# Two attention steps one chunk apart: transposes moved behind the scores, copies reordered

**Profile.** The page is one execution under the profiler, slowest core; times in us unless marked ns, Lnnn a source line. Parts: engine busy times, 40 slices in busy tenths (PEclk is TensorE's granted clock), DMA queues, the critical chain, the costliest instruction groups (busy, mean ns, idle before and its releaser), DMA issues.

```text
span 2642.5 us, 35484 instructions
## 1 busy us (share of the span) xinstructions
PE 2614.9 (99%) x13776; PEld 2231.0 (84%) x13776; DVE 1842.8 (70%) x2522; ACT 1376.3 (52%) x2012; POOL 77.0 (3%) x134
## 2 busy tenths in 40 slices
PE   8999999999999999999999999999999999999998
PEld 7888878888888888888888888888888888888886
DVE  7876788887888776655665566676565667765665
ACT  5137766654444654455445545544554565445543
POOL 0000000000000000000000000100010001000000
PEclk9999999999999999999999999999999999999999
DMA  9985577788989586655565565565446646654463
GB/s 388 409 332 174 168 257 270 274 295 310 330 320 340 199 299 208 199 191 182 193 200 191 182 207 179 176 207 185 166 141 195 231 162 192 217 184 165 144 222 128
DMA packets 164567, 595.33 MB, mean 225 GB/s; under 512 B 19360, under 2 KB 20416, under 8 KB 163888
## 3 DMA queue, kind: packets, MB, share of 16 engines
q1 hardware_dynamic: 158544, 574.00, 62.8%
q0 software_dynamic: 5856, 19.06, 2.4%
HBM read 584.53 MB, written 3.21 MB: 222 GB/s over the span
## 4 chain that ended last, share of the span: by engine, by line
PE 87%; DVE 6%; ACT 3%; DMA 2%; issue 2%; SPq 0%; DVEq 0%; ACTq 0%
PE bank L834 26%; PE bank L876 25%; PE bank L888 13%; PE bank L839 13%; DVE both_w L1692 2%; PE bank L851 1%; PE bank L817 1%; DMA raw<-in_w_x 1%; PE pX L982 1%; PE pS L922 1%; ACT both_w L1241 1%; DVE XC L2199 1%; DMA raw<-in_w_vw 1%; PE pS L851 1%; PE pX L851 1%
## 5 line engine op out<-in xcount | busy, mean ns | idle before, releaser
L1692 DVE TENSOR_TENSOR both_w<-raw,both_w 128x1024 fp32r<-128x1024 f32 x848 | 1023.5, 1217 | 521.1 <-ACT both_w L1241 517.2
L1241 ACT ACTIVATE both_w<-raw 128x1024 fp32r<-128x1024 f32 x848 | 881.3, 1050 | 629.1 <-PE bank L839 353.8
L876 PE MATMUL bank<-H,both_w 128*128 128x512 f32 x3232 | 776.0, 391 | 0.2 <-DVE XC L2199 0.2
L876 PEld LDWEIGHTS bank<-H,both_w 128*128 128x128 f32 x3232 | 593.1, 188 | 116.3 <-issue 1.3
L888 PE MATMUL bank<-H,both_w 128*128 128x256 f32 x3232 | 437.9, 285 | 0.9 <-DVE both_w L1692 0.9
L888 PEld LDWEIGHTS bank<-H,both_w 128*128 128x128 f32 x3232 | 419.9, 191 | 20.2 <-DVE both_w L1692 1.6
L834 PE MATMUL bank<-both_w,H 128*128 128x512 f32 x1152 | 290.4, 394 | 6.4 <-ACT both_w L1241 6.4
L834 PEld LDWEIGHTS bank<-both_w,H 128*128 128x128 f32 x1152 | 216.1, 189 | 51.9 <-ACT both_w L1241 6.4
L834 PE MATMUL bank<-both_w,F 128*128 128x512 f32 x1024 | 253.0, 389 | 0.0
L1744 DVE SCALAR_TENSOR_TENSOR raw<-raw,CR 128x1024 f32<-128x1024 f32 x192 | 232.4, 1219 | 16.7 <-DMA raw<-in_ada 16.0
L834 PEld LDWEIGHTS bank<-both_w,F 128*128 128x128 f32 x1024 | 192.1, 188 | 40.0
(11 more groups left out here) (330 smaller groups left out, 2359.0 us busy)
## 6 DMA issues: line engine op xcount, KB each, us to landing
raw<-in_w_in SPq DMA_DIRECT2D x296, 512.0 KB, 3.4
raw<-in_w_ff SPq DMA_DIRECT2D x256, 512.0 KB, 4.1
raw<-in_ada SPq DMA_DIRECT2D x192, 512.0 KB, 5.7
raw<-in_w_out SPq DMA_DIRECT2D x96, 512.0 KB, 4.6
raw<-in_w_sig SPq DMA_DIRECT2D x64, 512.0 KB, 4.8
raw<-in_w_vw SPq DMA_DIRECT2D x48, 512.0 KB, 4.1
raw<-in_w_x SPq DMA_DIRECT2D x32, 512.0 KB, 14.9
raw<-in_w_lru_out SPq DMA_DIRECT2D x32, 512.0 KB, 5.1
```

Of the source, the lines that this page charges most:

```text
L876: ins = pe.matmul(out[i].rearrange("p (a s) -> p a s", a=2), whi[:, s, at_:at_ + 128], both[:, :, kt, :], start=(c == 0 and k == 0), stop= ...
L1241: act.activation(whi[:, s, 0:el.n], raw[el.slot][:, 0:el.n], ACT.Copy).then_inc(s_hi, 1)
L1692: dve.tensor_tensor(wlo[:, s, 0:n], raw[el.slot][:, 0:n], v32(whi[:, s, 0:n]), ALU.subtract).then_inc(s_lo, 1)
```

**Starting point.**

| what | before |
|---|---|
| median of 3 runs | 2644.55 us (2644.29 to 2646.25) |
| profiled execution, its time | 2644.5 us |
| profiled execution, its span | 2642.5 us |
| TensorE (PE) busy | 2614.9 us, 99% of the span |
| VectorE (DVE) busy | 1842.8 us, 70% |
| ScalarE (ACT) busy | 1376.3 us, 52% |
| granted TensorE clock, mean | 0.999 |
| chain that ended last: PE, DVE, ACT | 87%, 6%, 3% |

**Task.**

```python
logits = jnp.einsum("bnqkgd,bnskd->bnkgqs", q, kb, ...) * (HEAD_DIM ** -0.5)
logits = jnp.where(valid[None, :, None, None], logits + bias[None, None], NEG_INF)
m = jnp.maximum(jnp.max(logits, axis=-1, keepdims=True), sink)
e = jnp.exp(logits - m)
p = e / (jnp.sum(e, axis=-1, keepdims=True) + jnp.exp(sink - m))
o = jnp.einsum("bnkgqs,bnskd->bnqkgd", p.astype(vb.dtype), vb)
```

**Patch.** On TensorE, the transposes of a round come one tick, and so one chunk of weights, behind the round's products and scores. Ahead of them TensorE now also waits until the bank of the products with the values has been copied out ("O"). On ScalarE, the copy of the outputs (AT) no longer waits for the transposes, and the copy of the turned weights (PT) moves from the round's second tick to its fifth, behind both exponentials and ahead of the weighing.

```diff
         def turn_both(b):
 
             clear("T")
+            clear("O")
             pe.wait_ge(s_pw, 2 * b + 2)
...
                     scores_both(advance)
+                yield
                 if 0 <= advance - 1 < NB:
                     turn_both(advance - 1)
-                yield from ticks(6)
+                yield from ticks(5)
...
                 if advance >= 2:
                     b = advance - 2
                     act.wait_ge(s_pv, 2 * b + 2)
-                    if b < NB - 1:
-                        act.wait_ge(s_tr, 2 * b + 4)
                     act.activation(AT[:, b, :]..., mirrored(pO[:, 0:256]...), ACT.Copy).then_inc(s_o, 2)
+                yield
+                for t in range(2):
+                    if advance < NB:
+                        exps(2 * advance + t, 2 * advance + t, 128 * (t + 1), True)
+                    yield
                 if 0 <= advance - 1 < NB:
                     b = advance - 1
                     act.wait_ge(s_tr, 2 * b + 2)
...
                     act.activation(PT[:, 0, :, :], pT[:, :]..., ACT.Copy)
                     act.activation(PT[:, 1, 0:2, :], pO[:, 256:512]..., ACT.Copy).then_inc(s_pt, 2)
-                yield
-                for t in range(2):
-                    if advance < NB:
-                        exps(2 * advance + t, 2 * advance + t, 128 * (t + 1), True)
-                    yield
                 for t in range(2):
                     if advance < NB:
                         weigh(2 * advance + t, 2 * advance + t, 128 * (t + 1))
```

**After the run.** Run time stayed within half a per cent, up by 0.14%.

| what | before | after |
|---|---|---|
| median of 20 runs | 2646.11 us (2644.28 to 2646.56) | 2649.51 us (2648.36 to 2651.54) |
| profiled execution, its time | 2644.5 us | 2649.49 us |
| profiled execution, its span | 2642.5 us | 2647.5 us |
| TensorE busy | 2614.9 us | 2616.9 us |

The kernel became slower by 3.4 us between the medians: the ratio is 1.0014, with an interval of 1.0008 to 1.002. The profiled execution of before was one of the shorter ones of its kernel, so the two traces stand 5.0 us apart. Nearly all of that arises in the stretch that the change touches: the last products with the values start at 631.91 us before and at 636.65 us after, 4.74 us later; the remainder of the program takes 2010.6 us before and 2010.9 us after.

What follows compares the result with a forecast made beforehand. TensorE was taken to bound the kernel where the change acts. The sum 2644.5 - 6.2 (old waits) + 3.4 (interruptions) + 6.9 (unit ends) + 3 (late copies) gave about 2651.5 us; predicted 2651, range 2646.5 to 2655.5.

Steps and rivals of the forecast that it cites:

- TensorE's old waits for the weighing: TensorE, 305 to 640 us: transposes wait for the weighing on ScalarE; one chunk more takes away about 6.2 us.
- the new wait stands behind a unit's end: Transposes wait for ScalarE's output copy, held behind the evacuation where a unit closes: four rounds, 6.9 us in all.
- ScalarE's late copies: At the start of the attention, ScalarE sometimes runs late with the output copy, so waits partly return: 3 us.
- A second interruption: TensorE leaves the large products a second time in each of 16 rounds: about 0.21 us each, 3.4 us added.
- the case within 0.2%: Whole kernel: time changes by no more than 0.2%, chance 0.32.

**Why the prediction was right in its direction and too high in its size.**

The main cause of the loss is TensorE's new wait for the output copy. Six of the sixteen rounds meet it, 8.7 us in the trace. With the transposes moved by one chunk but without this wait (and with ScalarE's order of before), the kernel took 2638.97 us against 2645.97 before and 2649.51 with the whole change; the last products with the values then start at 626.77 us in place of 636.65. So the wait costs 9.9 us, more than its idle time, and the move by itself gains 5.1 us in the traces. In the medians it gains 7.0 us: the profiled execution of before was 1.5 us under the median of its kernel, the other 0.4 us over its own. With all of the change kept and only the transposes one chunk later again, the kernel took 2639.80 us; with only the output copy one tick earlier, 2640.79 us.

Point by point:

- *A chunk of 2.72 us covers TensorE's old waits for the weighing, 6.2 us in five rounds.* Right: none is left. But not all of it was gained. In the first round a wait of 1.04 us for VectorE's low part of the next chunk came into view behind the 2.42 us that were taken away. On the other side, one of the old waits was followed by 3.4 us at TensorE's lower clock, 1.2 GHz, and this cost 1.4 us that the sum did not have.
- *In four rounds the new wait stands behind a unit's end: 2.4 us behind each of two gate units, 1.6 behind `siga`, 0.5 behind `ya`, 6.9 in all.* Right, round by round: 2.37, 2.37, 1.43 and 0.57 us of idle time, 6.7 in all. The unit lengths told which rounds, and the distance from the evacuation's start to the copy's end in the trace before, 2.2 us, told the size. The Trainium skill, "PSUM — Partial Sum Buffer", section "Engine vs sequencer instructions", says that ScalarE's queue is strict FIFO. The trace agrees: in one of the rounds behind a gate unit the copy starts at 489.20 us, right behind the evacuation's last step at 488.70.
- *ScalarE's late copies bring 3 us.* The mechanism was right, the size was not: 1.38 and 0.55 us, 1.9 in all. For the round under `siga` 3.6 us were read from the trace before, and 0.55 came. What failed was to take ScalarE's time from the old trace while TensorE's own time moved: by that round TensorE was 2.94 us later than before, through the waits ahead of it, while ScalarE's copy came at almost the same time as before (389.40 us in place of 389.51).
- *A second interruption costs 0.21 us, 3.4 us in sixteen rounds.* This is the term that was most in error. A round without a wait takes 18.95 us against 18.87, so 0.08 us each and about 1.2 us in all. The 0.21 was measured around all three small jobs together. Of it, 0.09 is paid going into the products with the values (they start 1.00 us behind the chunk's last group of products in place of 0.91); going into the transposes costs nothing (0.91). The other 0.12 is paid coming back to the large products (1.93 us from a chunk's first group to its second in place of 1.81). It is paid again behind the transposes (1.92), but these take 0.05 us less than right behind the scores (0.58 us to the next chunk in place of 0.63). So a cost at the entry to one job was charged to another, and a small gain was left out.
- *2651 us, in a range of 2646.5 to 2655.5, slower by over 0.2% with a chance of 0.64.* The time lies inside at 2649.51, but the loss, 0.14% by the ratio, belongs to the case within 0.2%, which had 0.32. Forecast was 6.5 us over the start of the sum, the profiled execution's 2644.5; the two traces differ by 5.0 us, and the medians by 3.4, as the median of before over 20 runs is 2646.11. The chance of a loss over 0.2% was given as if 2644.5 were the middle of the runs of before, and on a sum with the interruptions 2.2 us and the late copies 1.1 us too high. That the time still came within 1.5 us has some luck in it: the wait for the low part (1.0 us) and what the six waits cost beyond their idle time (1.2 us) were not in the sum either, and they made up for a part of what was too high; the lower clock that went away (1.4 us) worked the other way.

One rule bears on why the wait was put in. The Trainium skill, "PSUM — Partial Sum Buffer", section "PSUM bank collisions raise a hardware error", asks that accesses to PSUM be kept apart by semaphores by bank and quadrant, or more simply by bank, and not by address. The transposes of the shorter block write the bank that the copy reads, so by that rule one must wait for the other. No run here shows what happens otherwise. The runs show that it matters who waits: ScalarE waited 31.7 us for the transposes in the version with the move alone, and the kernel was 10.5 us faster than with TensorE waiting 8.7 us for the copy.

**What to carry to other kernels.**

When two engines must take turns at a buffer, let the one with spare time wait: an idle ScalarE cost nothing here, an idle TensorE cost its idle time and some more. Before a wait is put into the bounding engine's order, count which rounds meet the end of a larger unit, because there the other engine has its evacuation ahead of the work that is waited for; one chunk more of distance took away all but 0.5 us of the waits. And a wait that is read as a gain is worth only what the next late thing leaves of it: look at what else is due within that time.

**What the runs showed of the hardware.**

- A wait of TensorE behind large products costs more than its idle row says. The six waits show 8.7 us, and without them the kernel's last products with the values start 9.9 us earlier. Round by round, the kernel with the waits falls behind the one with the move alone by 0.17 to 0.22 us more than each row (2.58 us where the row says 2.37). One reason can be seen at the wait that ends at 489.68 us: TensorE had started its last eight products at 485.30, and such a group is followed after 1.81 to 1.84 us elsewhere, so about 2.55 us were lost.
- The lower clock did not follow each wait of such length. A wait of 2.22 us was followed by 3.4 us at half the granted clock; waits of 2.42, 2.37 and 2.37 us were not. Why that one was isn't shown. The Trainium skill, "TensorE: Matmul & The Clock Gate", Part 1, says that the activity window is free-running and is not reset when a kernel starts. No run here tests that, since none places the same gap differently on purpose.
- The 24 executions of before that were measured with the variants lie between 2644.15 and 2647.31 us, and the granted clock goes with the time: its mean over the whole execution is 0.999 in ten of the eleven up to 2645.51 us, and 0.998 in all thirteen from 2645.97 us on. With the move alone, the transposes one chunk later again, or the output copy one tick earlier, no mean is below 0.999, and each of these kernels stays within 1.7 us. So the longer executions of before had more time at a lower clock; where in them that time lay isn't known.
- A wait for a copy out of the same bank carries no releaser in the profile ("issue"). It was found by the copy's end, 0.1 us ahead of the transposes, and shown by the versions that avoid it.
